# Delta stage: the triangular inverse on four quarters of the array, two heads crossed, and other work placed between its products

## What was changed

With `CROSSED = 2`, heads 0 and 1 hold their U and W in the other half of the partitions, heads 2 and 3 as before. So one product's eight matmuls use all four 64x64 quarters of the array instead of the two on the diagonal, in the order of heads 0, 2, 1, 3. All three products of a level now lie in cells of one pair of PSUM banks per direction, and the order is: both W, both M products, both U products, where W waits for the U copy of the level before and the U product waits for the M copy. The query-key products are cut in two and stand in levels 2 and 3, the turns of values and keys mostly one level later and by direction, the outputs and states of the round before are read by VectorE in pieces inside levels 1 to 3, and the masked query-key and scaled-query products go to levels 3 to 5. The first transposed copies and the last copies into `dU` are four instructions of half the width instead of two. The tables of semaphore counts and the bank numbers, not shown, follow from this. The core of the diff:

```diff
+CROSSED = 2
...
+        def beside(hh, half):
+            return 1 - half if hh < CROSSED else half
+
+        def inverse_bank(p, r):
+            return 6 if (p, r) == (0, 0) else 4 * r
+
+        def cell(p, r, hh, which):
+            at = 512 * (inverse_bank(p, r) + hh // 2) + 256 * (hh % 2) + HB * which
+            return psum[:, at:at + HB]
+
+        def last_cell(r, hh):
+            at = 512 * (4 * r + 2 + hh // 2) + 256 * (hh % 2)
...
+        def four(at, which):
+            return psum[:, 512 * at:512 * at + 1024].rearrange("p (h x) -> p h x", h=HEADS)[:, :, HB * which:HB * which + HB]
...
+            def by_quadrant(order, f):
+
+                for hh in order:
+                    for half in range(2):
+                        i = f(hh, halves[half], halves[beside(hh, half)])
                 return i
...
+                def query_key(r, which):
+                    if p == 0:
+                        pe.wait_ge(sem("conv"), 4 * CONV)
                     else:
-                        act(r, "EG")
-                    if (p, r) == (0, 0):
-                        pe.wait_ge(sem("conv"), 4 * CONV)
-                    heads(r, 3, lambda hh, o: mm(o, tile(p, r, kT, hh), tile(p, r, qT, hh))).then_inc(sem(f"dn_pe{r}"), 1)
+                        pe.wait_ge(sem(f"dn_o{r}"), OS_DONE[p - 1] - (4 if p < PROMPT else 0))
+                    i = in_bank(query_key_bank(p, r), lambda hh, o: mm(o, tile(p, r, kT, hh), tile(p, r, qT, hh)), which)
+                    if which[-1] == HEADS - 1:
+                        i.then_inc(sem(f"dn_pe{r}"), 1)
...
                 for lev in range(1, LEVELS - 1):
                     for r in range(2):
-                        dve(r, f"PM{lev - 1}")
-                        in_halves(r, 0, 0, lambda hh, half, o: mm(o, dLnT[r][half, hh, half], dMh[r][half, hh, :])).then_inc(sem(f"dn_pe{r}"), 1)
-                        if lev == 1 and p and not (prompt and r):
-                            query_key(r)
-                        if lev == V_LEVEL and (p, r) in V_TILES:
-                            dve(r, "AT")
-                            if prompt:
-                                dve(1, "AT")
-                            pe.wait_ge(sem("qkv_act"), 12)
-                            heads(r, 3, lambda hh, o: pe.transpose(o, tile(p, r, vT, hh), ident)).then_inc(sem("vtok_mm"), 1)
-                        if lev == KT_LEVEL and not (prompt and r):
-                            dve(r, "AT")
-                            if (p, r) in V_TILES:
-                                pe.wait_ge(sem("vtok"), HEADS * (V_TILES.index((p, r)) + 1))
-                            heads(r, 3, lambda hh, o: pe.transpose(o, tile(p, r, kT, hh), ident)).then_inc(sem(f"dn_pe{r}"), 1)
-                    if lev == 1 and p == 0:
-                        query_key(1)
-                        query_key(0)
+                        dve(r, f"P{lev - 1}")
+                        if lev == 1 and p < PROMPT:
+                            act(r, "EG")
+                        by_quadrant((0, 2, 1, 3), lambda hh, own, other: mm(cell(p, r, hh, 0)[other], dLnT[r][own, hh, own], dMh[r][own, hh, :])) \
+                            .then_inc(sem(f"dn_pe{r}"), 1)
+                    if lev == 2 or lev == 3 and not prompt:
+                        query_key(lev - 2, (0, 1))
+                    if lev == V_LEVEL + 1 and (p, 1) in V_TILES:
+                        turn_values(1)
+                    if lev == KT_LEVEL[p] + 1 and not prompt:
+                        turn_keys(1)
                     for r in range(2):
-                        if lev == 1 and p:
-                            pe.wait_ge(sem(f"dn_o{r}"), OS_DONE[p - 1])
-                        if lev == 1 and prompt:
-                            pe.wait_ge(sem("dn_LT1"), 4 * (p + 1))
                         act(r, f"W{lev}")
-                        dve(r, f"P{lev - 1}")
-                        in_halves(r, 1, 0, lambda hh, half, o: mm(o, dUh[r][half, hh, :], dW[r][half, hh, :])).then_inc(sem(f"dn_pe{r}"), 1)
-                        in_halves(r, 2, 0, lambda hh, half, o: mm(o, dW[r][half, hh, :], dUh[r][half, hh, :])).then_inc(sem(f"dn_pe{r}"), 1)
+                        by_quadrant((0, 2, 1, 3), lambda hh, own, other: mm(cell(p, r, hh, 1)[own], dUh[r][other, hh, :], dW[r][other, hh, :])) \
+                            .then_inc(sem(f"dn_pe{r}"), 1)
+                    if lev == 2 or lev == 3 and not prompt:
+                        query_key(lev - 2, (2, 3))
+                    if lev == V_LEVEL and (p, 0) in V_TILES:
+                        turn_values(0)
+                    if lev == KT_LEVEL[p]:
+                        turn_keys(0)
+                    for r in range(2):
+                        dve(r, f"PM{lev}")
+                        by_quadrant((2, 3, 0, 1), lambda hh, own, other: mm(cell(p, r, hh, 2)[other], dW[r][other, hh, :], dUh[r][other, hh, :])) \
+                            .then_inc(sem(f"dn_pe{r}"), 1)
                 for r in range(2):
-                    dve(r, f"PM{LEVELS - 2}")
-                for hh in range(HEADS):
+                    dve(r, f"P{LEVELS - 2}")
+                for hh in (0, 2, 1, 3):
                     for r in range(2):
                         a, z = halves[r], halves[1 - r]
-                        i = mm(bank[4 * r][z, HB * hh:HB * hh + HB], dLnT[r][a, hh, z], dMh[r][a, hh, :])
+                        i = mm(bank[inverse_bank(p, r)][halves[beside(hh, 1 - r)], HB * hh:HB * hh + HB], dLnT[r][a, hh, z], dMh[r][a, hh, :])
                         if hh == HEADS - 1:
                             i.then_inc(sem(f"dn_pe{r}"), 1)
+
                 def next_R(r):
-                    pe.wait_ge(sem(f"dn_kgd{r}"), 8 * p + (4 if prompt else 8))
                     if p + 1 < NT:
                         issue_R(p + 1, r)
 
...
+            def output_tile(p, r):
...
+            def next_state(p, r, which):
+                if p == 0:
+                    dve.wait_ge(sem("state_in"), 32)
+                for hh in which:
+                    os_[r].add(V.scalar_tensor_tensor(state[r][:, hh, :], state[r][:, hh, :], d_egl[:, x(p, r, hh):x(p, r, hh) + 1],
+                                                      bank[4 * r + 2][:, P * hh:P * hh + P], ALU.mult, ALU.add))
...
-                if p:
-                    for r in range(2):
-                        outputs(p - 1, r)
...
+                def intra(r):
+                    pe_(0 if p == PROMPT else r, "QK")
+                    ds[r].add(V.tensor_tensor(dAT[r], query_key_bank(p, r).rearrange("p (h c) -> p h c", h=HEADS), dD[r], ALU.mult))
+
+                def scaled_queries(r):
+                    t = TILE[r][p]
+                    dve.wait_ge(sem(f"dn_act{r}"), act_value(p, "EG"))
+                    ds[r].add(V.tensor_tensor(dQG[r], qT[:, :, P * t:P * t + P], dQG[r], ALU.mult))
+
                 for lev in range(1, LEVELS - 1):
                     for r in range(2):
                         pe_(r, f"MM{lev}")
                         ds[r].settle()
-                        ds[r].add(blend(r, lev, 0, slice(0, P), in_bank(r, 1)))
+                        ds[r].add(blend(p, r, lev, 0))
+                    if lev == 1 and p:
+                        output_tile(p - 1, 0)
+                    if lev == 2 and 0 < p < PROMPT:
+                        next_state(p - 1, 0, (0, 1))
+                    if lev == 3 and 0 < p < PROMPT:
+                        next_state(p - 1, 1, (2, 3))
+                    if lev >= 4 and p < PROMPT:
+                        scaled_queries(lev - 4)
+                    for r in range(2):
                         pe_(r, f"MU{lev}")
-                        ds[r].add(blend(r, lev, 1, slice(0, P), in_bank(r, 2)))
-                    for r in range(2):
-                        t = TILE[r][p]
-                        if lev == 1:
-                            pe_(0 if p == PROMPT else r, "QK")
-                            ds[r].add(V.tensor_tensor(dAT[r], bank4(0 if p == PROMPT else r, 3), dD[r], ALU.mult))
-                        if lev == 2 and p < PROMPT:
-                            dve.wait_ge(sem(f"dn_act{r}"), act_value(p, "EG"))
-                            ds[r].add(V.tensor_tensor(dQG[r], qT[:, :, P * t:P * t + P], dQG[r], ALU.mult))
+                        ds[r].add(blend(p, r, lev, 1))
+                    if lev == 1 and p:
+                        output_tile(p - 1, 1)
+                    if lev == 2 and 0 < p < PROMPT:
+                        next_state(p - 1, 0, (2, 3))
+                        next_state(p - 1, 1, (0, 1))
+                    if 3 <= lev < 5:
+                        intra(lev - 3)
...
+V_LEVEL, KT_LEVEL = 3, (4, 4, 3, 3, 4)
```

More of the change, by code:

```diff
@@ L208, in build @@
         stats = sb("stats", NT * 12 + NT * 2 + NT + 24 + NT * 16)
-        bank = [ctx.enter_context(nc.psum_tensor(f"bank{i}", [P, 512], F32)) for i in range(8)]
+        psum = ctx.enter_context(nc.psum_tensor("bank", [P, 8 * 512], F32))
```

(167 more changed lines are left out.)

13 lines of the change are left out of this document (4 added, 9 removed).

## The program it belongs to

```python
lower = jnp.where(strict, jnp.einsum('bhncd,bhnsd->bhncs', kb, k) * decay, 0.0)
sol = lax.linalg.triangular_solve(eye + lower, rhs, left_side=True, lower=True, unit_diagonal=True)
u, w = sol[..., :dv], sol[..., dv:]
a_intra = jnp.einsum('bhncd,bhnsd->bhncs', q, k) * decay
def step(s, xs):                       # scan over the chunks
    v_new = ui - wi @ s
    o = (qi * exp(gi)) @ s + ai @ v_new
    s = s * exp(gl) + (ki * exp(gl - gi)).T @ v_new
```

## Where the time went without the edit

| | before |
|---|---|
| median of 3 runs | 1411.42 us (1410.39 to 1413.54) |
| profiled execution, its own time | 1406.4 us |
| its span | 1404.6 us |
| granted TensorE clock, whole span | 0.983 |
| PE busy / DVE busy / ACT busy, whole span | 1325.7 / 586.7 / 228.6 us |
| delta stage | about 321 to 507 us of the span |

### Its profile

How to read it: one execution, slowest core, us unless ns; L and a number is a source line. 1 busy time by engine, 2 the same in 40 slices (tenths; PEclk the granted TensorE clock), 3 DMA queues, 4 the chain that set the end, 5 groups by cost and what they waited for, 6 DMA issues and landing times.

```text
span 1404.6 us, 23653 instructions
## 1 busy us (share of the span) xinstructions
PE 1325.7 (94%) x10464; PEld 731.5 (52%) x10464; DVE 586.7 (42%) x1282; ACT 228.6 (16%) x464; POOL 135.6 (10%) x113
## 2 busy tenths in 40 slices
PE   6999999999999999999999968999999999999992
PEld 2455554657888865666754433443443444433430
DVE  6223236636677644543324773222423222222205
ACT  4311212234422322100100030000000000000001
POOL 0000000000000000000000010212222222223132
PEclk9999999999999999999999987999999999999996
DMA  9831214112000003210154089999999999999976
GB/s 386 374 120 51 99 56 154 60 61 77 2 2 3 3 17 156 114 60 0 60 180 165 30 311 347 401 398 402 400 400 395 402 391 403 403 400 402 418 299 163
DMA packets 32288, 300.74 MB, mean 214 GB/s; under 512 B 4251, under 2 KB 7451, under 8 KB 15676
## 3 DMA queue, kind: packets, MB, share of 16 engines
q1 hardware_dynamic: 21308, 272.51, 48.2%
q0 software_dynamic: 7760, 17.31, 5.0%
q10 hardware_dynamic: 3120, 9.44, 1.7%
HBM read 282.98 MB, written 17.83 MB: 214 GB/s over the span
## 4 chain that ended last, share of the span: by engine, by line
PE 56%; DMA 6%; DVE 3%; issue 0%; ACT 0%; SPq 0%; DVEq 0%
PE bank L685 54%; DMA ring<-w_e_down_dram 3%; DMA front<-w_e_down_dram 2%; PE bank L1112 1%; DVE stats L2216 0%; DMA y_dram<-front,misc 0%; DMA front<-u_dram,misc 0%; DVE misc L2082 0%; DVE hbuf L2222 0%; DVE misc L2080 0%; DMA hbuf<-y_dram 0%; DVE front L2083 0%; PE bank L1114 0%; DVE hbuf L2232 0%; DVE hbuf L2224 0%
## 5 line engine op out<-in xcount | busy, mean ns | idle before, releaser
L685 PE MATMUL bank<-front,ring 128*128 128x128 f32 (+3 forms) x1416 | 401.8, 442 | 2.8 <-ACT misc L1149 1.0
L685 PE MATMUL bank<-ring,front 128*32 128x256 f32 (+3 forms) x2640 | 351.3, 459 | 4.4 <-DVE front L2136 2.3
L685 PEld LDWEIGHTS bank<-front,ring 128*128 128x128 f32 (+1 forms) x1416 | 223.6, 189 | 181.7 <-issue 161.4
L685 PE MATMUL bank<-front 128*32 128x256 f32 (+4 forms) x3080 | 286.5, 357 | 7.2 <-DVE front L1809 4.8
L685 PEld LDWEIGHTS bank<-ring,front 128*32 128x32 f32 (+3 forms) x2640 | 152.2, 126 | 197.2 <-issue 161.7
L685 PEld LDWEIGHTS bank<-front 128*32 128x32 f32 (+3 forms) x3080 | 165.8, 136 | 116.3 <-issue 80.1
L685 PE MATMUL bank<-hbuf,front 128*32 128x256 f32 (+3 forms) x728 | 107.4, 433 | 0.4 <-DVE hbuf L1616 0.4
L1464 POOL DMA_INDIRECT y_dram<-front,misc x64 | 82.7, 1292 | 150.1 <-DVE front L2185 135.5
L2148 DVE STREAM_TRANSPOSE front<-front 32x256 f32<-32x256 f32 x180 | 78.1, 434 | 14.5 <-DMA front<-u_dram,misc 9.3
L1438 POOL DMA_DIRECT2D u_dram<-front x5 | 2.9, 572 | 819.4 <-DVE front L2017 819.4
L685 PEld LDWEIGHTS bank<-hbuf,front 128*32 128x32 f32 (+2 forms) x728 | 55.8, 138 | 48.3 <-issue 32.0
(11 more groups left out here) (306 smaller groups left out, 949.8 us busy)
## 6 DMA issues: line engine op xcount, KB each, us to landing
ring<-w_e_down_dram SPq DMA_DIRECT2D x18, 2048.0 KB, 26.2
ring<-w_e_gate_dram SPq DMA_DIRECT2D x16, 2048.0 KB, 25.9
ring<-w_e_up_dram SPq DMA_DIRECT2D x16, 2048.0 KB, 23.9
front<-w_e_gate_dram SPq DMA_DIRECT2D x12, 2048.0 KB, 26.1
front<-w_e_up_dram SPq DMA_DIRECT2D x12, 2048.0 KB, 26.2
ring<-w_in_dram SPq DMA_DIRECT2D x11, 2048.0 KB, 7.6
front<-w_e_down_dram SPq DMA_DIRECT2D x11, 2048.0 KB, 28.8
ring<-w_mod_dram SPq DMA_DIRECT2D x10, 2048.0 KB, 13.7
```

Of the source, the lines that this page charges most:

```text
L685: return pe.matmul(out, lhsT, rhs, start=(k == 0), stop=(k == n - 1))
```

## Expected

TensorE was taken to set the delta stage's pace, busy 35.6 of 38 us in one round. Gains of 2.4 us a middle round, about 11 us in five, less 1 us for key copies, gave 1411.4 - 10 = 1401.5 us, between 1393 and 1409.

## Timing with the edit

New time over old: 1.0043, so close to no change.

The changed kernel took 1416.88 us (median of 10 runs, 1414.17 to 1420.74) against 1410.44 us before (10 runs). The ratio is 1.0043, with a 95% interval of 1.0031 to 1.0056: slower by 6.4 us, where 10 us less were forecast.

A forecast was written before the change was run, and what follows sets the result against it.

The forecast's parts named there:

- half clock in half of the levels: Delta stage: TensorE, waiting in every level, gets half clock in half of 25 levels; adds 22 us, 1423 us; slower: 0.08.
- A product takes 0.35 us on four quarters: Delta-stage levels: each TensorE product falls from 0.5 to 0.35 us, TensorE's share of a level from 3.0 to 2.1 us.
- The longer chain makes a bare level of 2.95 us, hardly less than 3.03: Level with only the inverse: W, M and U products, each with copy and hand-over, take 2.95 us against 3.03.
- The query-key pieces go into the waits of the chain: Delta-stage levels: query-key pieces and VectorE's other work, 0.6 to 1.4 us a level, fill the chain's waits; the gain.
- 5.1, 3.8, 3.75, 3.4 and 3.4 us: Estimated levels 1 to 5 of a delta-stage round, together 19.5 us against 21.9 before.
- taken off 1 us in all for these copies: Delta stage: 1 us subtracted from the five rounds' gain for ScalarE's key copies standing in the way of W.
- 2.4 us in each middle round: Delta-stage gain per middle round, a little less in the first, about the same in the prompt's; about 11 us in five.

## Review

### Why the prediction was wrong

**The outcome.** 1401.5 us were forecast, 8% being given to a slower kernel; 1416.9 us came, ratio 1.0043 (1.0031 to 1.0056).

**What made it slower: TensorE's clock, shown.** A level of the doubling is a product W, then M, then U, each for both scan directions. In the kernel before, a query-key product stood between the two directions' W products of level 1 in every round but the first, and the granted clock was 1.00 throughout the stage. The change moved these products to levels 2 and 3, shortened the W product and made the copies ahead of the second W slower, and so left TensorE idle for 1.80 us between the two W products; around the end of this gap the granted clock fell to half, 1.2 GHz, in every round, and once more at the end of the prompt round. The mean clock over 187 us of the stage was 0.94, which is 2 x 0.06 x 187 = 22 us at half clock. There a U product of both directions takes 1.97 us against 1.15. With five filling matmuls of no use placed in that gap, and otherwise only one wait set a little earlier, the kernel took 1411.0 us, level with before (ratio 1.0005, 0.9994 to 1.0016). With ten of them the clock was 1.00 in the whole stage and the kernel took 1411.7. So the half clock is worth 5.2 to 5.9 of the 6.4 us by which the change lost (1416.9 - 1411.7 and 1416.9 - 1411.0). The Trainium skill ("TensorE: Matmul & The Clock Gate", section "What's actually happening") calls the throttled state the default, which activity releases. The second round agrees with that: in the changed kernel 0.46 us of work stand in the 2 us ahead of the fall, in the kernel with five filling matmuls 1.37 us in the same stretch, and there the clock held; but in the first and the fourth round it fell in spite of the filling.

The prediction did name this path, half clock in half of the levels, and priced it at 1423 us, but gave a slower kernel 8% without a reason; the rows that it had read showed a clock of 1.00. That was a fact about a schedule in which four of five gaps were full, and the change emptied them. The price was off as well: 22 us were added, and the half clock cost 4.5 us of the stage and 5 to 6 us of the kernel. The rest of the miss, 1411.0 or 1411.7 against 1401.5 us, is a gain that did not come.

**Why no gain was left at the held clock: the gain was mis-summed.** The forecast of 10 us was the sum of the following steps; "held" is the changed kernel with five filling matmuls.

- *A product takes 0.35 us on four quarters.* Nearly right on average, and wrong for one of three. At full clock the weight loads of one direction take 0.32 to 0.35 us for a W product, 0.28 for M and 0.50 for U, 0.37 on average, against about 0.5 a product before. The Trainium skill ("TensorEngine Tiling (Array Packing)", section "Key Properties") says that tiles load and multiply independently of each other; the W and M products agree (M of both directions 0.69 us, and 1.15 with no head crossed). The U product stays at 0.5, since it reads and writes the same half for every head. With no head crossed and all else as in the change, the kernel took 1423.1 us and the stage 12.4 us more than with the clock held. So the crossing did its part.
- *The longer chain makes a bare level of 2.95 us, hardly less than 3.03.* This failed. The terms named (three products of 0.35 us, copies of 0.43, 0.46 and 0.46, hand-overs of 0.1 to 0.2) add up to 3.0 to 3.6 us with six hand-overs, so 2.95 lay below the whole of that range. Level 5 of the third round, which has neither query-key products nor turns in it, took 3.79 us held and 3.37 before; with most of these pieces left out, levels 2 to 4 took 3.35 to 3.67 us, where a bare level before took 3.03.
- *The query-key pieces go into the waits of the chain.* This failed. Pieces are the halves of the query-key products and the turns (transposes by TensorE) that stand between the products of a level. The chain has few waits left, as the two directions fill each other's, and a piece in program order ahead of the M or the U product delays it. I gave levels 1 to 5 of a middle round 5.1, 3.8, 3.75, 3.4 and 3.4 us, 19.45 in all. Held, the second round's took 5.17, 3.87, 4.44, 3.89 and 4.27, 21.64 in all: levels 1 and 2 as estimated, so VectorE's moved work did shorten level 1 (6.57 us before), and levels 3 to 5 longer by 2.05 us. With three quarters of the query-key products and turns left out, they took 5.17, 3.35, 3.58, 3.41 and 4.21, 19.72 in all. In sum, then, my estimate was that of a chain nearly without pieces. Level 5 stays at 4.2 there, since key copies stand ahead of its W copy on ScalarE; in the third round, where they stand a level earlier, it took 3.78. I had taken off 1 us in all for these copies; by these two levels they cost about 0.4 us in a round.
- *2.4 us in each middle round.* This took one round for all. The second round's levels took 22.2 us before, but the third round's, which turn no values, took 20.26 and the prompt's 19.34; against 19.45 us that leaves 0.8 us and nothing to win. At the held clock the third round's levels took 21.00 and the prompt's 20.13, both longer than before.

Together, in the stage of the profiles: the new order and places without the crossing cost about 14.0 us, the crossing gives about 12.4 back, and the half clock adds 189.0 - 184.5 = 4.5 (the filled kernel still had some 7 us at half clock there); that is the 6.1 us by which the stage grew. Why the new order costs so much is shown in part: the pieces account for 1.5 to 1.9 us a round. The rest I read from the traces and did not test alone: the change lets the U product wait for the M copy, and the next W for the U copy, since it lays the cells of the three products in shared banks, and so even a bare level is 0.3 to 0.6 us longer than before. What came behind the stage moved by 1.7 us between the two profiled executions, which I leave unexplained.

### What to carry to other kernels

Work moved out of a gap of TensorE is not free even if the gap stays as long: the same rows must be read for the clock, and five gaps of 1.8 us cost 5 to 6 us here when left empty, and a few useless matmuls in each took that away, though five of them did not hold the clock in every round. Before counting work as "hidden in waits", list the waits that the new order leaves on that engine and compare them one by one with the pieces; here about 3.0 and 2.4 us of pieces, taken out of the second and the third round, shortened them by 1.9 and 1.5 us, so two thirds of their length had stood in the chain. And sum over the rounds as they are, not over the one round that was read closely.

### What the runs showed of the hardware that I had not expected

A fall to half clock came after a gap of 1.80 us between two short products, although TensorE was busy for 7.85 and 9.25 us of the 10 us stretches from 360 and from 370 us; the stretch at half clock lasted from about 370.4 to 373.7 us in the second round and some 7 us in the first. The gap alone did not decide it. With five filling matmuls in each of five like gaps the clock fell in two rounds and held in three; a gap of 1.21 us in every round of the uncrossed kernel was followed by one fall in five, and one in the first round of the kernel before by none. At the end of the prompt round, waits of 1.06 and 0.51 us between short products were followed by a fall in the changed kernel and by none with five or ten filling matmuls in level 1.

Halving the width of a masked copy saves little: four copies of 64x128 took 1.29 us where two of 64x256 took 0.92. With the two, in the kernel before and the uncrossed one, the second direction's W product starts 1.9 us behind the first, with the four 2.26, so these copies made 0.37 us of the gap of 1.80. No run kept the crossing with the wide copies, so whether that alone would hold the clock is open.
